# Another order for the eleven token tiles of an expert pass

### What does this kernel compute?

```python
gates = jnp.sum(jax.nn.one_hot(eidx, N_EXPERTS, dtype=jnp.float32) * w[..., None], axis=1)
...
    a = jnp.einsum('nd,edf->nef', xc, w_gate_e)      # w_gate_e (64, 1024, 256)
    b = jnp.einsum('nd,edf->nef', xc, w_up_e)
    hc = jax.nn.silu(a) * b * gc[..., None]
    return jnp.einsum('nef,efd->nd', hc, w_down_e)   # w_down_e (64, 256, 1024)
...
shared = (jax.nn.silu(xt @ w_gate_s) * (xt @ w_up_s)) @ w_down_s
return (routed + shared).reshape(B_, T_, D)
```

### What does the change do?

The table of tiles is served in another order. Each entry is (role, first row, end row, first place of the role's tokens). Everything else is derived from the table and unchanged in its text.

```diff
-PLACES = (((0, 0, 128, 0),),
-          ((3, 0, 96, 0), (0, 96, 128, 128)),
+PLACES = (((1, 0, 128, 0),),
           ((8, 0, 64, 0), (9, 64, 128, 0)),
-          ((1, 0, 128, 0),),
-          ((10, 0, 64, 0), (11, 64, 128, 0)),
           ((4, 0, 96, 0), (5, 96, 128, 0)),
           ((5, 0, 64, 32), (6, 64, 128, 0)),
           ((7, 0, 96, 0), (6, 96, 128, 64)),
+          ((10, 0, 64, 0), (11, 64, 128, 0)),
+          ((0, 0, 128, 0),),
+          ((3, 0, 96, 0), (0, 96, 128, 128)),
+          ((2, 0, 128, 0),),
           ((12, 0, 64, 0), (13, 64, 128, 0)),
-          ((2, 0, 128, 0),),
           ((14, 0, 64, 0), (15, 64, 128, 0)))
```

### What does the profiler show before the change?

How to read it: one execution, slowest core, us unless ns; L and a number is a source line. 1 busy time by engine, 2 the same in 40 slices (tenths; PEclk the granted TensorE clock), 3 DMA queues, 4 the chain that set the end, 5 groups by cost and what they waited for, 6 DMA issues and landing times.

```text
span 1181.6 us, 15556 instructions
## 1 busy us (share of the span) xinstructions
PE 1088.8 (92%) x5582; PEld 527.6 (45%) x5582; DVE 433.9 (37%) x932; ACT 198.0 (17%) x427; POOL 181.9 (15%) x240
## 2 busy tenths in 40 slices
PE   5999899998999987999799997989989989799997
PEld 3455455555777566644233342333333333333332
DVE  0444785404653356622122221222122312222165
ACT  4311111002333013001011110111111111111000
POOL 1012223102312001321112111121111111111100
PEclk9999999997999996989899998999989989899989
DMA  9789799854563912587999999999999998999595
GB/s 314 286 296 325 252 345 308 241 197 177 193 189 118 366 64 89 199 349 303 423 376 409 421 397 423 372 404 423 356 421 386 408 419 356 413 387 383 175 410 220
DMA packets 81055, 372.10 MB, mean 315 GB/s; under 512 B 12513, under 2 KB 27438, under 8 KB 52807
## 3 DMA queue, kind: packets, MB, share of 16 engines
q1 hardware_dynamic: 50160, 269.80, 58.1%
q0 software_dynamic: 23312, 69.67, 17.0%
q10 hardware_dynamic: 7540, 32.07, 7.6%
HBM read 354.24 MB, written 58.01 MB: 349 GB/s over the span
## 4 chain that ended last, share of the span: by engine, by line
PE 76%; DMA 15%; DVE 5%; SPq 2%; issue 2%; ACT 1%; DVEq 0%; POOLq 0%; ACTq 0%
PE pb L1534 22%; DMA mem<-in_w_up_e 12%; PE pb L1552 11%; PE pb L1237 10%; PE pb L1125 5%; PE pb L1392 4%; PE pb L1241 4%; PE pb L1464 3%; DMA mem<-own_d 2%; PE pb L1152 2%; PE pb L1370 2%; PE pb L1311 2%; PE pb L1588 1%; PE pb L1324 1%; SPq L709 1%
## 5 line engine op out<-in xcount | busy, mean ns | idle before, releaser
L1534 PE MATMUL pb<-mem 128*32 128x512 f32 (+2 forms) x1600 | 338.4, 630 | 42.5 <-DMA mem<-in_w_up_e 37.5
L1534 PEld LDWEIGHTS pb<-mem 128*32 128x32 f32 (+2 forms) x1600 | 107.9, 136 | 225.9 <-issue 220.9
L1552 PE MATMUL pb<-mem 128*32 128x512 f32 (+2 forms) x800 | 159.9, 596 | 2.8 <-ACT mem L1099 2.8
L2044 DVE SCALAR_TENSOR_TENSOR mem<-pb,mem 128x256 f32<-128x256 f32 x44 | 29.8, 678 | 289.7 <-ACT mem L1095 289.7
L1237 PE MATMUL pb<-mem 128*128 128x384 f32 x384 | 129.7, 492 | 0.0
L1125 PE MATMUL pb<-mem 128*128 128x128 f32 (+3 forms) x593 | 92.1, 288 | 30.7 <-DVE mem L1617 11.3
L1125 PEld LDWEIGHTS pb<-mem 128*128 128x128 f32 (+3 forms) x593 | 67.9, 147 | 112.0 <-issue 79.7
L842 POOL DMA_INDIRECT own_d<-mem x44 | 46.2, 1050 | 393.6 <-DVE mem L2051 265.3
L1237 PEld LDWEIGHTS pb<-mem 128*128 128x128 f32 x384 | 71.6, 191 | 57.3 <-issue 8.8
L1552 PEld LDWEIGHTS pb<-mem 128*32 128x32 f32 (+2 forms) x800 | 50.5, 130 | 80.6 <-issue 80.6
L2051 DVE COPY mem<-pb 128x512 f32<-128x512 f32 x44 | 30.4, 691 | 129.8 <-PE pb L1552 129.8
(11 more groups left out here) (264 smaller groups left out, 1009.2 us busy)
## 6 DMA issues: line engine op xcount, KB each, us to landing
mem<-in_w_gate_e SPq DMA_DIRECT2D x64, 1024.0 KB, 10.8
mem<-in_w_up_e SPq DMA_DIRECT2D x64, 1024.0 KB, 14.7
mem<-in_w_down_e SPq DMA_DIRECT2D x64, 1024.0 KB, 14.2
mem<-in_w_ada SPq DMA_DIRECT2D x24, 1024.0 KB, 9.2
mem<-own_d SPq DMA_DIRECT2D x32, 512.0 KB, 13.2
mem<-in_w_in SPq DMA_DIRECT2D x8, 1536.0 KB, 13.1
mem<-new_d POOLq DMA_DIRECT2D x16, 512.0 KB, 7.8
out<-in_cache_k_w ACTq DMA_DIRECT2D x8, 1020.0 KB, 8.0
```

What stands on the lines that cost most here:

```text
L1534: mm = eng.matmul(pb[t % 2][lo:hi, :].rearrange("p (q f) -> p q f", q=2), lhsT=xT[:, k, lo:hi], rhs=wgu[SERVED.index(c) % WB_N][:, :, k, : ...
L1552: mm = eng.matmul(pb[2 + half][lo:hi, :], lhsT=he[:, f, lo:hi], rhs=wdn[SERVED.index(c) % WB_N][:, f, 512 * half:512 * half + 512], start= ...
```

### How fast was the old version?

| | |
|---|---|
| median of 3 runs | 1184.41 us (1183.73 to 1185.79) |
| the profiled execution | 1183.86 us |
| its span | 1181.6 us |
| TensorE busy | 1088.8 us, 92% of the span |
| VectorE busy | 433.9 us, 37% |
| ScalarE busy | 198.0 us, 17% |
| GpSimd busy | 181.9 us, 15% |
| DMA | 372.10 MB, mean 315 GB/s over the span |
| gate and up products (L1534) | 338.4 us in 1600 matmuls, 42.5 us idle before them, 37.5 of it ended by the weights' transfer |
| down products (L1552) | 159.9 us in 800 matmuls, 2.8 us idle before them |
| share of the chain of waits | TensorE 76%, DMA 15%, of it the up weights' transfer 12% |

### What did the forecast say?

The prediction took transfers, about 146 us a pass against TensorE's 136, as the bound. Passes falling from 150.2 to 146 or 147 us would give 13 to 17 us over four: 1170 us, range 1160 to 1184.

### Did it help?

Run time went down by 0.62%.

The kernel with the new order takes 1174.47 us, the median of 8 runs (1172.01 to 1176.73), beside 1181.82 us for the kernel before in 8 runs (1176.96 to 1185.79). The ratio is 0.9938, with a 95% interval of 0.9919 to 0.9957: 0.6% faster, about 7.3 us. The profiled execution has a span of 1170.3 us, 11.3 less than the one profiled before. Beside the later experiments the kernel before took 1180.24 us (20 runs) and 1180.51 (12 runs); set against those, the gain would be about 6 us.

The account below looks back on a forecast made before the run.

Parts of the forecast that it names:

- TensorE's work does not set the pace of a pass: Expert loop: TensorE is busy nearly all the time, about 136 us a pass, yet transfers of about 146 us set the pace.
- its 146 us of transfers: Each pass of 150.2 us: about 4.3 us of idle transfer time in four stretches, leaving about 146 us of transfers.
- The waits were forecast ahead of tiles 1, 2 and 10: Third pass: TensorE would wait for weights ahead of tiles 1, 2 and 10 in place of 4, 5 and 10.
- I find it never empty: each load's buffer is free some microseconds before its turn: Load queue followed tile by tile in the new order: it never runs empty, since buffers come free ahead of each load.
- the prediction's prices: Transfer times assumed when following the queue: 6.1 us for a gate and up pair, 3.0 for a down matrix.
- the pass falls from 150.2 to 146 or 147 us: Every pass of the expert loop would shorten to about the time its transfers take.
- four passes give 13 to 17 us: The total gain over the loop's four passes, with each pass falling from 150.2 to 146 or 147 us.
- a first buffer that comes free after tile 0: New order: the first buffer frees after tile 0, the next two after tile 1; before, none until tile 1's products.
- The way to the other side: Tiles 9, 10, 1, 2 crowd four buffers, queue idles in tiles 6 to 8: 1.5 us more a pass, 1190 us; slower 0.12.

### Why the gain came, and half of it did not

The main cause of the measured 7.3 us is one gate and up load in the first pass. The kernel keeps four sets of weight buffers, and the fifth role's weights go where the first one's were. Before, that buffer was in use until tile 1, because the first role stretched over tiles 0 and 1; the load went out at 533.87 us and the DMA engines stood nearly still from 531 to 536 us (share 0.17). With a role that ends with tile 0 put first, it went out at 521.53 us and the share stayed at 0.98 to 1.02 until 546 us. In the traces the first pass fell from 132.50 to 123.46 us (2.4 of it a slow clock at tile 0, seen in both traces that serve the old order), the three later ones together by only 2.4.

The load was tested by itself. Held back to the end of tile 1, in the first pass only and with nothing else changed, it made tile 10 begin 6.9 us later in the first pass and 7.1 us later in the last. That kernel took 1177.62 us, 3.2 us more than the new order, and 2.9 us less than the kernel before in the same session (ratio 0.9974, 0.9948 to 1.0000) where the full change was 7.3 under. By the medians, then, the load is worth 3.2 to 4.4 us, about half of the gain. By the traces it is 6.6 of 11.2 us: the loop, from tile 0's first product to the last down product, took 585.2 us in the new order, 591.8 with the load held and 596.4 before. Of the other 4.6 us, 2.4 are the slow clock.

Point by point:

- That TensorE's work does not set the pace of a pass was right. With a quarter of the gate and up products left out, TensorE was busy 10 to 15 us less in a pass, and a pass became at most 2.4 us shorter. That the transfers set it instead fits the DMA share of 0.98 to 0.99 in those passes, but their rate wasn't separated from the wait for one of only four buffer sets.
- That a pass could come down to its 146 us of transfers was hopeful. The estimate took every stretch below a share of 1.02 for idle time that could be won back; but even relieved of that TensorE work the second and third pass took 146.98 and 148.13 us, with idle stretches left (0.58 from 840 to 845 us).
- The waits were forecast ahead of tiles 1, 2 and 10, and are there: 1.30, 5.52 and 6.15 us in the third pass.
- The step that failed is "I find it never empty: each load's buffer is free some microseconds before its turn". The DMA share still fell to 0.83 and 0.90 between 841 and 851 us, and to 0.56 between 946 and 951. When tile 2 began, at 832.33 us, two down loads and two pairs of gate and up loads had been issued behind the one it had waited for. At the prediction's prices, 3.0 and 6.1 us, that is 18 us of work, but the engines were full for only 12 us more, until 844. Those prices amount to 146 us for the 48 loads of a pass, gathers and scatters included; at the 422 to 426 GB/s of full stretches a load of 1,024 KB takes about 2.5 us by estimate, and the six about 15. And a down load first in SyncE's order held up a gate and up load whose buffer was free 4.6 us earlier. Getting that out of the way, by issuing down loads one place later, didn't shorten a third pass either (149.93 us): the gap moved to tile 7 (0.67 from 895 to 900 us), where roles 0 and 3 now end together.
- So "the pass falls from 150.2 to 146 or 147 us" was wrong for the later passes: 149.4 and 150.0, and 145.5 for the fourth, which was 146.8 before. In all seven traces with the full products the third pass took 149.9 to 150.9 us, whatever the order.
- The term of the sum "four passes give 13 to 17 us" was made of four like parts. Measured, it was one large part and three small ones: 9.0, 0.8, 0.4 and 1.2 us in the traces. The first pass, which starts with buffers filled beforehand, was not looked at by itself, though it is there that a load could start 12 us sooner. The sign was right, and for a reason that was named, a first buffer that comes free after tile 0. That 1174.47 us lies within the range of 1160 to 1184, 4.5 above the forecast 1170 and with about half the forecast gain, is in part luck: the first pass gave more than twice its share and so made up for later ones that gave little.
- The way to the other side, a queue that idles in the sparse tiles 6 to 8, did not happen in this order (share 0.97 to 1.02 from 881 to 916 us), but it is real: with the tile of roles 10 and 11 moved up to third place, the share fell to 0.31 from 910 to 915 us, at tile 7, and the kernel took 1182.68 us, 0.27% more than before.

Neither half of the change gains anything alone. With the first tile freeing its buffer but three two-expert tiles in a row, the first pass kept most of its gain (126.19 us) and the later passes gave it back (151.35, 150.94 and 150.46 us). With the tiles set apart but the old pair of tiles first, the first pass took 128.08 us, the others what they took before, and the whole 0.20% more than before. Why that last kernel is measurably slower rather than equal isn't settled; its trace shows 2.7 us lost to a slow product at the last tile 10.

### What carries over to other kernels?

In this loop, where TensorE's work did not set the pace, moving the waits about won little in the later turns, and a gap that was closed let the queue run ahead into another. Look at the first turn by itself: it starts with filled buffers, a gap there was not made up later (6.9 us at the first tile 10, 7.1 at the last), and it was there that a buffer freed one tile sooner paid. Before a gap in the DMA share is entered as a gain, take work off the engine that frees the buffers and see how far the turn really shrinks.

### What did the runs show of the hardware?

Weights did not land in the order in which they were issued. In the trace after, these two loads of one queue were issued at 918.06 and 919.30 us (a down matrix and, behind it, a gate matrix), and the answers for each give the time from issue to landing:

```profile
L657 SPq DMA_DIRECT2D mem<-in_w_down_e x1: 333/333/333, 918.1 to 918.1; - x1
...
DMA to landing us min/median/max: 11.7/11.7/11.7
```

```profile
L653 SPq DMA_DIRECT2D mem<-in_w_gate_e x1: 333/333/333, 919.3 to 919.3; - x1
...
DMA to landing us min/median/max: 10.2/10.2/10.2
```

The first landed at 929.8 us and the second at 929.5. The Trainium skill, page "DMA: Bandwidth & Descriptors", section "Queues, rings and completion order", says that completion isn't first in, first out even on one issuing engine's queue, because a copy is split over several rings; the trace agrees, by 0.3 us. Here, then, the order of issue on one queue wasn't the order of landing.

The full stretches of 5 us shown here moved 422 to 426 GB/s, and whole later passes 392 to 407. The Trainium skill, page "DMA: Bandwidth & Descriptors", section "Specifications", gives a ceiling of 435 GB/s for the sixteen engines; no stretch shown here passes it.

TensorE's first products after a wait for weights often ran slow: after 6.15 us of waiting 16 matmuls took 5.83 us instead of 3.65, and the granted clock of the stretch from 831 to 836 us, behind the 5.52 us wait, was 0.66. After waits of 1.30 and 1.78 us they took 3.65. The length of the wait alone doesn't decide it: in the first pass of the kernel with a quarter of the products left out, 16 matmuls took 3.65 us after a wait of 3.59. That kernel had more such waits, and the granted clock of its third pass was 0.89 where it is 0.97 with all the products; of some 20 us of work left out, only 10 to 15 showed as less busy time.
